# A two-layer trunk on eight cores: two weight tiles waiting in half of the split ring, and sums taken ahead of splits in the last group

## The edit

In the attention loop the split ring is used with two of its four entries from gate half 4 on, and gate halves are split later. The other two entries, high and low, hold the first two weight tiles of layer 0's output projection; ScalarE's queue loads them in step 3. Everything behind them in the load order moves up by two places. The output projection's halves 1 to 3 are split after the loop. In layer 1's last group `move_low` and `read_own` stand ahead of the splits that they stood between.

```diff
+RING_SLOTS = 2
...
+def ring_entry(n):
+
+    few = HALVES * W_GATE + SPLITS <= n < HALVES * W_OUT0
+    return n % (SPLITS // 2 if few else SPLITS)
...
@@ load_order
+        if kt == 4:
+            order += [(late.pop(0), SLOTS + LATE_SLOTS + LAST_SLOTS + n) for n in range(RING_SLOTS)]
         if kt >= 4 and kt % 2 == 0:
             order.append((late.pop(0), SLOTS + kt // 2 - 2))
...
+ENTRY = [ring_entry(n) for n in range(HALVES * W_END)]
+USED_BEFORE = [max([m + 1 for m in range(n) if ENTRY[m] == ENTRY[n]], default=0) for n in range(HALVES * W_END)]
+IN_RING = (HALVES * W_OUT0 + 2, HALVES * W_OUT0 + 3)
...
 def split_in(kt):
 
-    return SPLITS + kt if kt < GATE_TRANSPOSED + 2 else SPLITS + kt - 1 if kt > GATE_TRANSPOSED + 2 else None
+    return None if kt < 2 else kt + 2 if kt < GATE_TRANSPOSED + 2 else kt + 1 if kt > GATE_TRANSPOSED + 2 else None
...
+        with ExitStack() as first_pieces:
+            sb("high_entries", [P, SPLITS // 2, PART], F32, first_pieces)
+            in_high = sb("in_high", [P, PIECE], F32, first_pieces)
+            sb("low_entries", [P, SPLITS // 2, PART], F32, first_pieces)
+            in_low = sb("in_low", [P, PIECE], F32, first_pieces)
+            in_ring = (in_high, in_low)
...
@@ w_high (n % SPLITS is ENTRY[n] in low_part, wide, wide_own and out_rows too)
-                wait(act, w_used, n - SPLITS + 1)
-                nc.scalar.copy(wh[:, n % SPLITS, :], raw_part(w, i)).then_inc(w_hi, 1)
+                wait(act, w_used, USED_BEFORE[n])
+                if n in IN_RING:
+                    act.wait_ge(w_lo, n - 1)
+                nc.scalar.copy(wh[:, ENTRY[n], :], raw_part(w, i)).then_inc(w_hi, 1)
...
@@ scalar: the attention loop, and behind it
                 if split_in(kt) is not None:
                     w_high(HALVES * W_GATE + split_in(kt))
+                if kt == 3:
+                    act.wait_ge(w_used, HALVES * W_GATE + SPLITS)
+                    for i in range(RING_SLOTS):
+                        act.dma_start(in_ring[i][:, :], w_wide[W_OUT0, i]).then_inc(landed[SLOTS + LATE_SLOTS + LAST_SLOTS + i], 16)
...
+            for i in range(1, SPLITS):
+                w_high(HALVES * W_OUT0 + i)
             for c in range(len(CHUNKS)):
                 y_high(c)
...
@@ scalar: layer 1's last group
             piece_high(*rows_of(10))
-            w_high(SPLIT_OF[b, 0])
             move_low(STAGES * LAST + GATE)
-            w_high(SPLIT_OF[b, 1])
+            piece_high(b, 0)
             piece_high(*rows_of(11))
             gate1_silu(LAST)
             piece_high(b, 1)
             piece_high(b, 2)
             piece_high(b, 3)
+            move_low(STAGES * LAST + B)
             piece_high(*rows_of(12))
-            w_high(SPLIT_OF[rows_of(13)[0], 2 * rows_of(13)[1]])
-            move_low(STAGES * LAST + B)
-            w_high(SPLIT_OF[rows_of(13)[0], 2 * rows_of(13)[1] + 1])
             f_end_high(0, GROUP - 1)
+            piece_high(*rows_of(13))
             piece_high(*rows_of(14))
...
@@ vector: the same three places, with w_low, read_own, piece_low and f_end_low
```

More of the change, by code:

```diff
@@ L218, in trunk @@
         ring = sb("ring", [P, SLOTS, PIECE])
-        wh = sb("w_high", [P, SPLITS, PART], F32R)
-        wl = sb("w_low", [P, SPLITS, PART], F32R)
+        with ExitStack() as splitting:
+            wh = sb("w_high", [P, SPLITS, PART], F32R, splitting)
+            wl = sb("w_low", [P, SPLITS, PART], F32R, splitting)
+        with ExitStack() as first_pieces:
[4 more added lines that the diff above has]
+            in_ring = (in_high, in_low)
+        sb("halves", [P, 2 * SPLITS * PART])
         with ExitStack() as layer0:
@@ L286, in trunk @@
         ps = ctx.enter_context(nc.psum_tensor("ps", [P, 8, 512], F32))
-        landed = [sem(f"landed{i}") for i in range(SLOTS + LATE_SLOTS + LAST_SLOTS)]
+        landed = [sem(f"landed{i}") for i in range(SLOTS + LATE_SLOTS + LAST_SLOTS + RING_SLOTS)]
         params_landed, mask_landed = sem("params_landed"), sem("mask_landed")
@@ L334, in slot @@
                 return late_ring[:, i - SLOTS, :]
-            return (last_a, last_u)[i - SLOTS - LATE_SLOTS][:, :]
+            if i < SLOTS + LATE_SLOTS + LAST_SLOTS:
+                return (last_a, last_u)[i - SLOTS - LATE_SLOTS][:, :]
+            return in_ring[i - SLOTS - LATE_SLOTS - LAST_SLOTS][:, :]
         def wait_landed(engine, what):
@@ L341, in low_part @@
         def low_part(engine, n, w, i):
-            return engine.tensor_tensor(wl[:, n % SPLITS, :], raw_part(w, i), wh[:, n % SPLITS, :].bitcast(F32), ALU.subtract)
+            return engine.tensor_tensor(wl[:, ENTRY[n], :], raw_part(w, i), wh[:, ENTRY[n], :].bitcast(F32), ALU.subtract)
         def raw_part(w, i):
@@ L413, in _ @@
                 late = SLOT_OF[n] - SLOTS
+                if late >= LATE_SLOTS + LAST_SLOTS:
+                    continue
                 if BEFORE[n]:
@@ L663, in _ @@
                 for i in range(HALVES):
-                    if w > W_OUT0 or i >= SPLITS - 1:
+                    if w > W_OUT0 or i >= SPLITS:
                         w_high(SPLIT_OF[w, i])
@@ L914, in _ @@
                     u_scale(kt, a)
+            for i in range(1, SPLITS):
+                w_low(HALVES * W_OUT0 + i)
             gate_copy(1)
@@ L1113, in _ @@
             piece_low(*rows_of(10))
-            w_low(SPLIT_OF[b, 0])
             read_own(LAST, GATE)
-            w_low(SPLIT_OF[b, 1])
+            piece_low(b, 0)
             times_u_end(1)
@@ L1125, in _ @@
             conv_end(2)
+            read_own(LAST, B)
             piece_low(*rows_of(12))
-            w_low(SPLIT_OF[rows_of(13)[0], 2 * rows_of(13)[1]])
-            read_own(LAST, B)
-            w_low(SPLIT_OF[rows_of(13)[0], 2 * rows_of(13)[1] + 1])
             scale_c_end(3)
@@ L1132, in _ @@
             f_end_low(0, GROUP - 1)
+            piece_low(*rows_of(13))
             times_u_end(3)
@@ L1154, in wide @@
                     last = nc.tensor.matmul(ps[0:Q, bank, :], (xs_low if product == 1 else xs_high)[:, kt, :],
-                                            (wl if product == 2 else wh)[:, n % SPLITS, columns],
+                                            (wl if product == 2 else wh)[:, ENTRY[n], columns],
                                             start=kt == 0 and product == 0, stop=kt == KT - 1 and product == 2)
@@ L1166, in wide_own @@
                     for part in (wh, wl):
-                        last = nc.tensor.matmul(ps[0:2 * OWN, BANK_OWN, :], x1_both[:, kt, :], part[:, n % SPLITS, WIDE * k:WIDE * (k + 1)],
+                        last = nc.tensor.matmul(ps[0:2 * OWN, BANK_OWN, :], x1_both[:, kt, :], part[:, ENTRY[n], WIDE * k:WIDE * (k + 1)],
                                                 start=kt == 0 and part is wh, stop=kt == KT - 1 and part is wl)
@@ L1179, in out_rows @@
                         for part in (wh, wl):
-                            last = nc.tensor.matmul(ps[0:2 * OWN, bank, :], fs[:, kt, :], part[:, n % SPLITS, WIDE * k:WIDE * (k + 1)],
+                            last = nc.tensor.matmul(ps[0:2 * OWN, bank, :], fs[:, kt, :], part[:, ENTRY[n], WIDE * k:WIDE * (k + 1)],
                                                     start=kt == 0 and part is wh, stop=kt == KT - 1 and part is wl)
```

## The computation

```python
D_MODEL, SEQ, DEPTH = 2048, 512, 2
def reference(x, ...):                       # float32 throughout
    # layer 0: stick-breaking attention, 16 heads of 128
    q, k, v, gate = split(rmsnorm(x, norm_g[0]) @ sb_w_in, 4)
    ...                                      # a = stick-breaking weights of q and k
    x = x + ((a @ v) * silu(gate)) @ sb_w_out
    # layer 1: short gated convolution of width 3
    b, c, u, gate = split(rmsnorm(x, norm_g[1]) @ sc_w_in, 4)
    y = causal_conv(c * u, conv_w) + conv_b
    return x + (b * y * silu(gate)) @ sc_w_out
```

## Baseline

| what | value |
|---|---|
| time, median of 3 | 650.3 us (649.88 to 650.36) |
| the profiled execution's own time | 646.0 us |
| its span, slowest core | 644.3 us (cores 642.7 to 644.3) |
| TensorE busy | 616.4 us, 96% |
| VectorE, ScalarE busy | 341.0 us (53%), 292.7 us (45%) |
| moved by DMA | 178.65 MB, mean 277 GB/s |
| chain that ended last | TensorE 76%, DMA 12%, VectorE 6%, ScalarE 3% |
| issue to landing, w_v tiles in the ring, 1 MB | 9.2 us median |
| issue to landing, stores of 64 KB | 1.7 us median |
| mean granted clock of the cores | 0.978 to 0.981 |

### Profiler output for the unedited kernel

The page is one execution under the profiler, slowest core; times in us unless marked ns, Lnnn a source line. Parts: engine busy times, 40 slices in busy tenths (PEclk is TensorE's granted clock), DMA queues, the critical chain, the costliest instruction groups (busy, mean ns, idle before and its releaser), DMA issues.

```text
span 644.3 us, 10155 instructions; the slowest of 8 cores (642.7 to 644.3 us)
## 1 busy us (share of the span) xinstructions
PE 616.4 (96%) x4366; PEld 552.6 (86%) x4366; DVE 341.0 (53%) x459; ACT 292.7 (45%) x356; POOL 1.2 (0%) x9
## 2 busy tenths in 40 slices
PE   6999999999999999999999999999999999999955
PEld 5555999999999999999999856689999999899753
DVE  4787433355464342222222389963556756876446
ACT  4664335545338252222222288844336535645223
POOL 0000000000000000000000000000000000000000
PEclk8999999999999999999999999999999999999958
DMA  8999999669429844779579999999999999999941
GB/s 242 331 342 345 324 315 311 187 190 307 157 75 305 276 164 145 228 249 297 197 242 305 309 310 341 344 339 339 335 336 340 341 340 339 330 344 339 343 157 33
DMA packets 30735, 178.65 MB, mean 277 GB/s; under 512 B 3228, under 2 KB 7452, under 8 KB 10268
## 3 DMA queue, kind: packets, MB, share of 16 engines
q1 hardware_dynamic: 30320, 177.29, 83.3%
q10 hardware_dynamic: 372, 0.73, 0.5%
HBM read 177.48 MB, written 0.52 MB: 276 GB/s over the span
## 4 chain that ended last, share of the span: by engine, by line
PE 76%; DMA 12%; DVE 6%; ACT 3%; issue 1%; SPq 1%; DVEq 0%; ACTq 0%
PE ps L1365 15%; PE ps L1154 11%; PE ps L1323 10%; PE ps L1261 10%; PE ps L1242 8%; PE ps L1338 8%; PE ps L1167 7%; DMA ring<-w_wide 7%; DMA late_ring<-w_wide 5%; PE ps L1180 4%; DVE w_low L342 4%; PE ps L1289 2%; PE ps L1277 1%; ACT w_high L463 1%; PE ps L1187 1%
## 5 line engine op out<-in xcount | busy, mean ns | idle before, releaser
L342 DVE TENSOR_TENSOR w_low<-ring,w_high 128x1024 fp32r<-128x1024 f32 x104 | 123.5, 1220 | 91.0 <-ACT w_high L463 91.0
L463 ACT CAST w_high<-ring 128x1024 fp32r<-128x1024 f32 x104 | 105.2, 1046 | 96.5 <-PE ps L1154 53.1
L342 DVE TENSOR_TENSOR w_low<-late_ring,w_high 128x1024 fp32r<-128x1024 f32 x58 | 69.1, 1219 | 44.7 <-ACT w_high L463 44.6
L463 ACT CAST w_high<-late_ring 128x1024 fp32r<-128x1024 f32 x58 | 58.5, 1045 | 58.9 <-PE ps L1180 17.3
L1261 PE MATMUL ps<-qp,x_halves 128*128 128x288 f32 (+2 forms) x528 | 78.3, 297 | 0.0
L1338 PEld LDWEIGHTS ps<-u,ring 128*128 128x128 f32 x512 | 68.6, 191 | 3.0
L1261 PEld LDWEIGHTS ps<-qp,x_halves 128*128 128x128 f32 x528 | 69.1, 190 | 0.1
L1365 PEld LDWEIGHTS ps<-x_gained,late_ring 128*128 128x128 f32 x544 | 66.2, 200 | 1.2
L1338 PE MATMUL ps<-u,ring 128*128 128x72 f32 x512 | 66.9, 266 | 0.0
L1323 PE MATMUL ps<-a,x_split 128*128 128x288 f32 x480 | 66.4, 295 | 0.0
L1323 PEld LDWEIGHTS ps<-a,x_split 128*128 128x128 f32 x480 | 65.5, 188 | 0.8
(11 more groups left out here) (136 smaller groups left out, 679.7 us busy)
## 6 DMA issues: line engine op xcount, KB each, us to landing
ring<-w_wide SPq DMA_DIRECT2D x52, 1024.0 KB, 18.2
late_ring<-w_wide SPq DMA_DIRECT2D x28, 1024.0 KB, 19.0
late_ring<-w_n SPq DMA_DIRECT2D x17, 1024.0 KB, 21.7
ring<-w_k SPq DMA_DIRECT2D x16, 1024.0 KB, 13.8
ring<-w_v SPq DMA_DIRECT2D x16, 1024.0 KB, 9.2
ring<-w_n SPq DMA_DIRECT2D x12, 1024.0 KB, 23.7
ring<-w_g SPq DMA_DIRECT2D x8, 1024.0 KB, 8.2
x_raw<-x_k SPq DMA_DIRECT2D x16, 256.0 KB, 9.5
```

The costliest lines, as they stand in the source:

```text
L342: return engine.tensor_tensor(wl[:, n % SPLITS, :], raw_part(w, i), wh[:, n % SPLITS, :].bitcast(F32), ALU.subtract)
L463: nc.scalar.copy(wh[:, n % SPLITS, :], raw_part(w, i)).then_inc(w_hi, 1)
```

## Forecast, written ahead of the run

The prediction took layer 1's last group as bound by the weight stream, plus an ordering loss at the end. 12 us off and 8.5 to 10 back gave net 2.5 us, 650.3 to 647.8 us, range 639.5 to 652.5.

## On the chip

Run time went up by 1.5%.

The change makes the kernel slower: 660.2 us (median of five runs, 659.96 to 660.3) against 650.3 us of the kernel before, timed beside it. The ratio is 1.0153, with a 95% interval of 1.0138 to 1.0168. The forecast was 647.8 us, range 639.5 to 652.5. Some executions of every kernel are slower, with a lower granted clock on some cores of a die; all times and ratios here leave them out, and where one of them was profiled, a core at its full clock is read.

What follows compares the result with a forecast made beforehand.

Steps and rivals of the forecast that it cites:

- the two early tiles: Layer 0's first two output projection tiles, loaded early in the attention loop; counted within the 89 tiles left near 352 us.
- the idle time before the last transposes: Layer 1's last group: 8.0 us idle called an ordering loss; moving sums ahead of splits takes about 12 us off.
- The step that failed: Attention loop, step 10: TensorE's wait for v tile 9 was counted as some 4 us.
- the stream was expected to resume near 352 us: Attention loop, step 14: v tile 15 waits for gate half 15, so the weight stream idles until near 352 us.
- A second term: Weight stream from near 352 us: 89 tiles at 3.1 us each, last landing near 628 us against about 620 before.
- the three splits behind the loop: After the attention loop: three moved splits delay the output projection by 3 us more, hidden behind the stream.
- 12 against 8.5 to 10: Whole kernel: 12 us off by the last group's order, 8.5 to 10 back by the half ring, net 2.5 us.
- Its own way to a slower kernel: Waits for v tiles 9 and 15 each 3 us longer, stream ends at 634, time about 653 us; slower overall 0.22.

## Review

### Why the prediction was wrong

The main cause of the slowdown, as the runs show it: splitting the gate halves later holds the ring slots of weight tiles that later v tiles must use. The loads behind them go out in one order from SyncE's queue, so 6.7 MB fewer arrive by the end of the attention loop (202 against 244 GB/s over 160 us), and the weight stream ends near 642.5 us instead of 620. With the two kinds of tiles in slots of their own (and the gate tiles later in the load order, as these slots require), and everything else of the change kept, the kernel took 0.984 of the time before instead of 1.015. With the two early tiles left out, and everything else of the change kept, it took 1.026.

Point by point:

- The prediction said that the idle time before the last transposes is a loss by order, worth 12 us. Right in its mechanism. The reordering alone brought 9.6 us (ratio 0.9852). It was 2.4 us too high: the last output rows now wait 1.91 us for their own operand, and their first matmuls run slow behind that wait.
- It said that TensorE would wait some 4 us for v tile 9 in step 10. Right: 4.30 us.
- The step that failed: it put the price of that wait at its own length. The granted clock fell to its lower level behind it (0.50 from 320 to 330 us), six matmuls took 1.55 us instead of 0.78, and the time from step 10's sums to step 12's rose from 17.3 us (310.48 to 327.79) to 27.4 us (312.99 to 340.41), by 10.1 us and not 4. With added matmuls that filled this wait and the shorter one in step 9, the clock stayed full, step 12 came 3.8 us sooner and the kernel was 3.6 us faster (1.0097 of the time before, 1.0067 to 1.0127, instead of 1.0153). This is not by itself the whole miss.
- So the stream was expected to resume near 352 us, with v tile 15, and did at 360.3: some 6 us of that are this step, and 2 us are the offset between the core that the forecast was read from and the slowest core after.
- A second term was too small: the pace from there. 89 tiles were taken at 3.1 us each, 276 us, without a gap, and they took 282. Of these 6 us some 4 fall in the first 20 (265 GB/s from 360 to 380 us instead of 338; the DMA share was 0.00 from 360 to 362), and the later rate was 336 GB/s. Resume and pace together put the end of the stream at 642.5 and not 628 us, 14 us later, and the kernel came 12.4 us later than forecast (660.2 against 647.8).
- It counted the two early tiles as won. They were, about 6.8 us, as long as the stream was behind. With slots of their own for the gate tiles they brought no measurable gain: the stream then met full slots at 367.7 us and ran dry at 376.
- It put the three splits behind the loop at 3 us, hidden behind the stream. The trace shows 2.9 us of idle time, and whether it is hidden depends on the stream: it is in the change, where the DMA share is 0.97 from 380 to 385 us, and it is not with slots of their own for the gate tiles, where the share is 0.07 from 376 to 378.

The balance: 9.6 us won by the order of the sums, 17 us lost by the half ring (+2.63% alone), and 2.5 us of the won time lost again when both are together. These 2.5 us are only just beyond the noise; that TensorE waits for tiles anyway at the end of a late stream may be behind them, and no run shows it. That is 9.9 us slower. The prediction had 12 against 8.5 to 10, where its own end of the stream, 628 against 620 us, gives 8. Its own way to a slower kernel had the stream end at 634 us for longer waits on v tiles; the waits were as long as reckoned, and what followed them was not.

The Trainium skill, page "DMA: Bandwidth & Descriptors", section "Anatomy of one DMA — SWDGE (gpsimd) path", notes that the DMA engines do not wait on semaphores; the sequencer that issues does, ahead of dispatch. The trace agrees for SyncE's queue: it did not issue v tile 9 until the low part of half 11 was written at 315.49 us; then v tile 9 left at 315.52 and the next tile at 315.89.

### What to carry to other kernels

When a split, cast or copy is moved later to save buffer space, look at what its source buffer is reused for: in a ring that several kinds of tiles share, one late consumer holds a load of another kind, and an in-order queue passes that on to all loads behind it. Give tiles with different lifetimes slots of their own. Loading further ahead pays only while slots are free between the loop and the next consumer, so look for the moment at which every slot is full before counting the bytes as won; and price a wait of TensorE together with the matmuls that run slower after it.

### What the runs showed of the hardware

- A wait can cost more than its length. In the change, 4.30 us of idle time of TensorE were followed by a stretch at the lower of its two levels, 1.2 GHz: from 321.4 to 330.4 us the work between two steps' sums took 9.0 us, and 4.7 in the run in which added matmuls kept the clock at 1.00. In another run, with added matmuls in that wait alone, the clock fell behind a wait of 2.06 us one step earlier; on another core of the same execution it stayed at 1.00 behind a wait of 1.99 us, so the length of the wait alone does not tell which it will be. In the kernel before, TensorE was idle for 8.02 us at the end, and 32 matmuls then took 7.10 instead of 3.69 us. The Trainium skill, page "TensorE: Matmul & The Clock Gate", section "Part 1: The HAM clock gate", says that the clock has the levels 1.2 and 2.4 GHz and that activity is what releases it from the lower one. The traces agree: durations double at a granted clock of 0.50, and matmuls whose product nobody reads held the clock at 1.00.
- A 1 MB tile that was issued into a hole of the stream (v tile 9; the DMA share was 0.34 from 310 to 320 us) was in use 5.9 us after its issue (315.52 to 321.43); at 338 GB/s its bytes alone take 3.1. Four more tiles were issued behind it by 318 us, so not all of the difference is the start of a transfer.
